# A gated recurrence, a long convolution and an MLP on eight cores: the turn into convolution phases by TensorE, and a new order of casts and loads

### What is the reference?

```python
hn = rmsnorm(x, norm_mix)
xr, gate, glu_v, glu_g = split(hn @ w_in, 4)              # 4 x 512
xr_c = causal_dwconv(xr, w4)                              # 4 taps
r, i = sigmoid(blockdiag(xr_c, w_r)), sigmoid(blockdiag(xr_c, w_i))
a = exp(-8 * r * softplus(-lam))
h = scan(h * a + sqrt(1 - a**2) * i * xr_c)               # along time
y_rnn = h * gelu(gate)
v = glu_v * sigmoid(glu_g)
y_conv = silu(layernorm(causal_dwconv(v, w31)))           # 31 taps
mix = concat([rmsnorm(y_rnn), rmsnorm(y_conv)])
x = x + mix @ w_out
x = x + square(relu(rmsnorm(x) @ w_up)) @ w_down          # 1024 -> 4096 -> 1024
y = rmsnorm(x, norm_final)                                # also: last rows of xr, v and h as states
```

### What was edited?

- The turn of the GLU output is done by 16 matmuls per chunk with 0/1 weights (`turnw`) into four PSUM banks, evacuated half by ScalarE and half by VectorE; the output of the convolution for chunk 0 is turned back in the same way (16 matmuls) straight into `mix`, and no longer passes through DRAM. The other chunks still do, with 4 transfers for a piece in place of 16.
- For jobs 0 to 5 the square, the root and the product run in pieces, and the scan with its carry in two halves; gates come ahead of the next prefix block's statistics.
- Half of the early `w_in` loads wait for prefix block 1; the casts of `w_up` and `w_dn` start after head block 2 has landed (but for one).
- Four of the eight `w_up` pieces are cast straight into the places where the first up projections read them, and are then stored to DRAM for the later chunks.
- Some work moves between engines: four weight folds to GpSimd, the squares of the conv output from GpSimd to ScalarE (S = 0) and from ScalarE to GpSimd (S = 1); the first chunk's MLP statistics move behind its first down tile.

```diff
+def job_parts(r):
+
+    return 2 if r <= NP else 1
...
+        def turn_w(i, q):
+
+            return turnw[:, 96 + 128 * i - 32 * q:224 + 128 * i - 32 * q]
...
-        tiles = t_statP(0) + t_xrP(0) + t_conv4(0) + t_statP(1) + t_xrP(1) + t_gates(0)
+        tiles = t_statP(0) + t_xrP(0) + t_conv4(0) + t_gates(0) + t_statP(1) + t_xrP(1)
...
+            def turn(c):
+                n = full_n(c) if c < NM - 1 else full_n(c) + HALO
+                for i in range(4):
+                    b = bank("tv", c, i)
+                    if i == 0:
+                        e.wait_ge(v_glu, 4 * c + 4)
+                    for q in range(4):
+                        ins = e.matmul(b[:, :n].rearrange("p (a b) -> p a b", a=4), lhsT=turn_w(i, q), rhs=V[:, :, q:n:4], start=(q == 0), stop=(q == 3))
+                    ins.then_inc(p_tv, 1)
+
+            def turn_back():
+
+                w = MCH[0][1] // 4
+                e.wait_ge(v_yc, 16)
+                for q in range(4):
+                    b = bank("tb", q)
+                    for i in range(4):
+                        ins = e.matmul(b[:, :4 * w].rearrange("p (a b) -> p a b", a=4), lhsT=turn_w(q, i), rhs=vyS[0][:, i:16:4, 0:w], start=(i == 0), stop=(i == 3))
+                    ins.then_inc(p_tb, 1)
 
...
+            def turn_copy(c, i):
+                w0, w = phase_cols(c)
+                e.wait_ge(p_tv, 4 * c + i + 1)
+                e.activation(out=VP[:, i:16:4, w0:w0 + w], in_=bank_of("tv", c, i)[:, :4 * w].rearrange("p (a b) -> p a b", a=4), func=AF.Copy).then_inc(a_tv, 1)
+
+            def back_copy(q):
+                n = MCH[0][1]
+                e.wait_ge(p_tb, q + 1)
+                e.activation(out=mix[:, 4:8, q:n:4], in_=bank_of("tb", q)[:, :n].rearrange("p (a b) -> p a b", a=4), func=AF.Copy).then_inc(a_tb, 1)
...
+                k = 4 // job_parts(r)
+                for h in range(job_parts(r)):
+                    e.wait_ge(g_a2, a2_no(r, k * h + k - 1))
+                    e.activation(out=mb[:, k * h:k * h + k, :n], in_=mb[:, k * h:k * h + k, :n], func=AF.Sqrt, scale=-1.0, bias=1.0).then_inc(a_sqrt, 1)
...
-                rstd_p(r + 1)
                 tables(SET_EXP)
                 if r == 0:
                     e.wait_ge(v_ini, 2)
                     e.wait_ge(v_sqp, 1)
                 for j in range(4):
                     gate_tanh(r, j)
+                tables(SET_LN)
                 for j in range(4):
                     exp_a(r, j)
-                if r == 1:
-                    fold_wb(4)
+                rstd_p(r + 1)
                 if r == 2:
-                    fold_wb(6)
-                    fold_wb(7)
                     square_h(0)
                     rstd_h(0)
                 sqrt_m(r)
-                if r == 1:
-                    fold_wb(5)
+            fold_wb(6)
+            fold_wb(7)
             for i in range(3):
...
                     gate_tanh(r, j)
+                square_h(i + 1)
                 for j in range(4):
                     gelu(i, j)
-                tables(SET_LN)
+                if i == 0:
+                    rstd_p(4)
+                rstd_h(i + 1)
+                for k in range(2):
+                    turn_copy(i, k)
                 for j in range(4):
                     exp_a(r, j)
-                if i == 0:
-                    rstd_p(4)
-                square_h(i + 1)
-                rstd_h(i + 1)
                 sqrt_m(r)
...
-                for o, n, s in phase_pieces(c):
-                    ins = e.scalar_tensor_tensor(out=VN[:, 4 * j:4 * j + 4, s:s + n // 4].rearrange("p q s -> p s q"),
-                                                 in0=tg[j % 2][:, o:o + n].rearrange("p (s q) -> p s q", q=4), scalar=1.0,
-                                                 in1=b[:, o:o + n].rearrange("p (s q) -> p s q", q=4), op0=ALU.add, op1=ALU.mult)
+                for o, n, s in v_pieces(c):
+                    ins = e.scalar_tensor_tensor(out=V[:, j, s:s + n], in0=tg[j % 2][:, o:o + n], scalar=1.0, in1=b[:, o:o + n],
+                                                 op0=ALU.add, op1=ALU.mult)
                 ins.then_inc(v_glu, 1)
...
             def cast_weights(k):
+
                 for _ in range(k):
                     i = casts[0]
-                    if i >= 16:
-                        return
                     casts[0] += 1
-                    if i < 8:
-                        e.dma_start(out=wup_b[i], in_=wup_d[i], max_dma_last_dim=16384).then_inc(d_cu, 16)
+                    if i < 4:
+                        e.dma_start(out=wup_b[4 + i], in_=wup_d[4 + i], max_dma_last_dim=16384).then_inc(d_cu, 16)
                     else:
-                        e.dma_start(out=wdn_b[i - 8], in_=wdn_d[i - 8], max_dma_last_dim=16384).then_inc(d_cd, 16)
+                        e.dma_start(out=wdn_b[i - 4], in_=wdn_d[i - 4], max_dma_last_dim=16384).then_inc(d_cd, 16)
+
+            def cast_wu(i):
+
+                e.dma_start(out=wu[i].rearrange("p a b -> p (a b)"), in_=wup_d[i], max_dma_last_dim=16384).then_inc(d_wq[i], 16)
+
+            def fold_wb(i):
+                e.wait_ge(d_wb[i], 16)
+                e.tensor_scalar(out=w_bcd[:, :, 512 * i:512 * (i + 1)], in0=wst_b[i].rearrange("p (a b) -> p a b", a=3), scalar1=cv(CV_GMIX + i),
+                                scalar2=None, op0=ALU.mult).then_inc(g_wb, 1)
 
...
+                for js in ([(0, 1), (1, 2), (2, 3), (3, 4)] if r <= NP else [(0, 4)]):
+                    e.wait_ge(a_exp, 4 * r + js[1])
+                    e.tensor_tensor(out=mb[:, js[0]:js[1], :n], in0=ta[:, js[0]:js[1], :n], in1=ta[:, js[0]:js[1], :n], op=ALU.mult).then_inc(g_a2, 1)
...
             tail_x(3)
             build_wph(0, 4)
-            cast_weights(2)
+            e.wait_ge(d_x[0], 32)
             for i in range(3):
                 r = i + EARLY
-                build_wph(4 + 4 * i, 7 + 4 * i)
                 cast_weights(2)
+                build_wph(4 + 4 * i, 6 + 4 * i)
                 square_a(r)
-                build_wph(7 + 4 * i, 8 + 4 * i)
-                cast_weights(2)
+                build_wph(6 + 4 * i, 8 + 4 * i)
+                cast_weights(1)
                 tail_x(r + 1)
             cast_weights(2)
             ln_sub(0)
-            for b in range(4):
-                square_yc0(b)
             e.wait_ge(p_glu, 8 * NM)
             for k in range(2):
                 e.dma_start(out=w_out[:, 4 * k:4 * k + 4, :].rearrange("p a b -> p (a b)"), in_=wout_d[:, k * 4096:(k + 1) * 4096],
                             max_dma_last_dim=4096).then_inc(d_wo, 16)
+            e.wait_ge(p_xrh, 4 * NM)
+            cast_wu(0)
+            e.wait_ge(p_gate, 4 * NM)
+            cast_wu(1)
             tail_x(6)
-            mix_c(0)
+            e.wait_ge(p_dw, 32)
+            cast_wu(2)
+            cast_wu(3)
             ln_sub(1)
             for c in range(NM):
                 n = MCH[c][1]
@@ -1413,6 +1517,12 @@
                     F = 32 * c + f
...
-            def turn(c):
-
-                col, w = phase_cols(c)
-                e.wait_ge(v_glu, 4 * c + 4)
-                for i in range(4):
-                    for q in range(4):
-                        e.dma_start(out=VP[32 * q:32 * q + 32, i:16:4, col:col + w],
-                                    in_=VN[32 * i:32 * i + 32, q:16:4, 0:w]).then_inc(d_vt, 16)
-
-            def spill_y(S, b):
+            def spill_y(S):
+
                 o, n = SUP[S]
-                e.wait_ge(v_yc, 16 * S + 4 * b + 4)
+                e.wait_ge(v_yc, 16 * S + 16)
                 for q in range(4):
-                    e.dma_start(out=yc_d.rearrange("(i c) (j q) s -> j q c i s", i=4, j=4)[b, q][:, :, o:o + n],
-                                in_=y_out(S, b)[32 * q:32 * q + 32]).then_inc(d_syc, 16)
+                    e.dma_start(out=yc_d[:, :, q, o:o + n].rearrange("j (i c) s -> c (j i) s", i=4), in_=y_tiles(S, 0, 16)[32 * q:32 * q + 32]).then_inc(d_syc, 16)
+
+            def keep_wu(i):
+                e.wait_ge(d_wq[i], 16)
+                e.dma_start(out=wup_b[i], in_=wu[i].rearrange("p a b -> p (a b)")).then_inc(d_wk[i], 16)
 
             def load_xr(c):
                 c0, n = MCH[c]
@@ -1476,19 +1580,18 @@
             def load_yc(c):
                 o = MCH[c][0] // 4
...
-            for i in (0, 4, 1, 5):
+            for i in (0, 4):
+                load_wb(i)
+            e.wait_ge(d_xp[1], 16)
+            for i in (1, 5):
                 load_wb(i)
...
+                    load_xr(0)
                 if i == 3:
                     e.wait_ge(v_hn, 16)
                     load_xh(4)
-                turn(i)
-                if i == 1:
-                    load_xr(0)
-                if i == 3:
                     load_xr(1)
                     load_gg(0)
...
-            e.wait_ge(d_cu, 128)
-            load_wu(0)
-            e.wait_ge(p_gate, 4 * NM)
-            load_wu(1)
-            for b in range(4):
```

(91 more changed lines are left out.)

319 lines of the change are left out of this document (169 added, 150 removed).

### What does the profiler show before the change?

One profiled execution on the slowest core, in us unless ns is written; L12 is line 12 of the kernel. 1 busy time (PEld: TensorE's weight loads), 2 busy tenths in 40 slices (PEclk: granted clock), 3 DMA queues, 4 the chain that ended last, 5 costly groups with the idle time before them and its releaser, 6 DMA issues.

```text
span 1009.9 us, 13455 instructions; the slowest of 8 cores (994.4 to 1009.9 us)
## 1 busy us (share of the span) xinstructions
PE 831.3 (82%) x4484; PEld 448.1 (44%) x4484; DVE 475.9 (47%) x647; ACT 424.1 (42%) x650; POOL 178.4 (18%) x124
## 2 busy tenths in 40 slices
PE   1676486843879958689699998999899998999995
PEld 0332143411436527355355554555455554555553
DVE  5267663833452764536432456225831357325213
ACT  2168634441536465387230562236430572314201
POOL 0111702423110440412200132001400022001100
PEclk9798697975979978798799999999999999999998
DMA  8953499995795949545925478245954379345252
GB/s 239 264 100 33 55 117 148 182 167 110 118 126 155 151 109 207 170 143 144 317 87 181 170 205 316 84 167 163 265 199 167 128 200 267 139 167 172 78 193 79
DMA packets 78146, 163.67 MB, mean 162 GB/s; under 512 B 29696, under 2 KB 62976, under 8 KB 65792
## 3 DMA queue, kind: packets, MB, share of 16 engines
q1 hardware_dynamic: 70416, 140.30, 45.9%
q0 software_dynamic: 7664, 22.51, 17.7%
HBM read 165.61 MB, written 34.25 MB: 198 GB/s over the span
## 4 chain that ended last, share of the span: by engine, by line
PE 58%; DMA 12%; DVE 10%; SPq 6%; ACT 6%; issue 5%; POOL 2%; DVEq 0%; ACTq 0%; POOLq 0%
PE ps L595 21%; PE ps L574 18%; DMA xall<-xT 6%; PE ps L380 5%; PE ps L477 5%; SPq L1451 4%; DVE ti L1009 4%; DMA xcb<-yc_spill 2%; PE ps L366 2%; SPq L1458 2%; PE ps L398 2%; DMA ti<-xT 1%; PE ps L436 1%; PE ps L417 1%; DVE ti L1003 1%
## 5 line engine op out<-in xcount | busy, mean ns | idle before, releaser
L595 PE MATMUL ps<-r 128*128 128x428 bf16 (+1 forms) x1280 | 236.6, 345 | 20.7 <-DVE r L1256 11.1
L574 PE MATMUL ps<-hn,r 128*128 128x428 bf16 (+1 forms) x1280 | 236.4, 344 | 3.6 <-ACT ta L672 3.3
L595 PEld LDWEIGHTS ps<-r 128*128 128x128 bf16 x1280 | 125.0, 98 | 129.5 <-issue 26.6
L574 PEld LDWEIGHTS ps<-hn,r 128*128 128x128 bf16 x1280 | 125.3, 98 | 109.4 <-issue 8.1
L1256 DVE TENSOR_TENSOR r<-r 128x428 bf16<-128x428 f32 (+1 forms) x120 | 81.7, 689 | 108.1 <-ACT r L913 107.9
L913 ACT ACTIVATE r<-ps 128x428 f32<-128x428 f32 (+1 forms) x160 | 81.6, 521 | 121.3 <-PE ps L574 104.3
L1415 POOL TENSOR_TENSOR r<-r 128x428 bf16<-128x428 f32 (+1 forms) x40 | 44.3, 1107 | 436.7 <-ACT r L913 436.7
L380 PE MATMUL ps<-hn,r 128*128 128x428 bf16 (+2 forms) x480 | 98.9, 364 | 15.6 <-DVE r L1053 8.8
L366 PE MATMUL ps<-xall,onesM 128*128 128x428 bf16 (+3 forms) x112 | 31.5, 442 | 60.2 <-ACT xall L644 26.3
L380 PEld LDWEIGHTS ps<-hn,r 128*128 128x128 bf16 x480 | 49.2, 103 | 60.9 <-issue 26.3
L477 PE MATMUL ps<-r 128*128 128x428 bf16 (+1 forms) x320 | 60.6, 351 | 7.6 <-POOL r L1368 7.6
(11 more groups left out here) (126 smaller groups left out, 904.9 us busy)
## 6 DMA issues: line engine op xcount, KB each, us to landing
r<-wup_b SPq DMA_DIRECT2D x40, 1024.0 KB, 7.2
r<-wdn_b SPq DMA_DIRECT2D x40, 1024.0 KB, 5.1
xall<-xT SPq DMA_DIRECT2D x8, 1712.0 KB, 20.9
wup_b<-w_up POOLq DMA_DIRECT2D x8, 1024.0 KB, 22.1
wdn_b<-w_dn POOLq DMA_DIRECT2D x8, 1024.0 KB, 17.5
r<-w_in_b SPq DMA_DIRECT2D x8, 768.0 KB, 24.8
yT<-xall SPq DMA_DIRECT2D x3, 1712.0 KB, 13.8
gg_spill<-r SPq DMA_DIRECT2D x4, 856.0 KB, 8.3
```

The source lines that it names most:

```text
L574: ins = e.matmul(b[:, :n], lhsT=wu[U % 4][:, k, mi * 128:(mi + 1) * 128], rhs=hn[:, k, :n], start=(k == 0), stop=(k == 7))
L595: ins = e.matmul(b[:, :n], lhsT=wd[U % 3][:, k, :], rhs=hT[:, k, :n], start=(k == 0), stop=(k == 31))
```

### How long did it take before?

| | before |
|---|---|
| median of 3 runs (lowest, highest) | 1015.74 us (1013.5, 1016.22) |
| the profiled execution's own time | 1011.49 us |
| its span, slowest core | 1009.9 us |
| TensorE busy | 831.3 us, 82%, 4484 matmuls |
| VectorE / ScalarE / GpSimd busy | 475.9 / 424.1 / 178.4 us |
| mean granted TensorE clock of that core | 0.919 |
| chain that ended last, by engine | PE 58%; DMA 12%; DVE 10%; SPq 6%; ACT 6%; issue 5%; POOL 2% |
| of it, the turn's issues on SyncE (L1451) | 4% |
| DMA packets | 78146, of which 29696 under 512 B |

### Faster or slower?

Change in run time: -1.2%.

The changed kernel takes 1002.63 us (median of 4 runs, 1002.18 to 1003.16) beside 1014.77 us: ratio 0.988, interval 0.9863 to 0.9897. It is faster by 12 us where 53 were forecast. The profiled execution took 1002.77 us, its slowest core spans 1000.1 us.

The account below looks back on a forecast made before the run. Ahead of the first up projection, single chains and transfers holding TensorE were taken as the bound, plus one wait just behind. Terms -5 -12 -15 -24 -12 -4 +14 = -58 us, taken as -54: 962 us, 8 in 10 between 938 and 990.

Parts of the forecast that it names:

- The price of a turning matmul: 80 matmuls turning and 16 turning back, priced at no more than 0.183 us each, 17.6 us, part in idle time.
- +14 us: Added cost of the turning matmuls, partly in idle time, and 24 evacuations on two busy engines: about +14 us.
- About -5 us: Input block ending a 24.34 us step gets its turn ahead of half the early weight loads: about -5 us.
- About -4 us a job: Prefix jobs: squares cut in four, root, product and scan in halves; about -4 us each for three jobs, -12 us summed.
- -15 us: Second head block's 39.17 us load competes with casts; with them waiting, about 22 us, so -15 us.
- -24 us: 24.2 us wait for reloaded conv input behind 32 small SyncE transfers; these gone and reload issued earlier: about -24 us.
- -12 us: Waits of 8.8 us (in-projection banks behind VectorE product) and 7.6 us (conv half of mix through DRAM) mostly go.
- "-4 us" at the first down projection: 9.60 us wait on a late GpSimd copy of reloaded output; four transfers replace sixteen: about -4 us.
- The strongest way to slower: Four casts into place start after the conv, delaying ninth to seventeenth up tiles: about 1,026 us; slower overall given 0.04.

### Why was the prediction wrong?

The direction was right and the size was not: 53 us were forecast and 12 us came. Two costs hold 23 of the 41 us that were missing: the turning matmuls cost twice what they were priced at, and weight folds that the change gives to GpSimd hold up VectorE. With the turn read contiguously (which turns the wrong columns and so measures the price alone) and the folds off GpSimd the kernel takes 984.7 us where the changed one takes 1008.3 us on the same chip.

The main cause of the 12 us is a balance. By the start of the four-tap conv of job 5, the first of the core's own chunks, the kernel is 26.5 us ahead. Of this, 12.8 us are there by job 4, from the input loads and the prefix jobs (the recurrence ahead of the core's own half). Most of the rest is the reload of the conv input, for which TensorE was idle 24.2 us before and is not now; a turn of 6.3 us and a wait for the third head block that is 9.2 us longer stand against it. Of the 31.8 us of new turning matmuls 19.2 us lie between the convs of jobs 5 and 6, where TensorE has little idle time; there 15 us are given back. And one of the prefix jobs, whose scans stand still beside GpSimd's folds, became 3.6 us longer instead of 4 us shorter.

- **The price of a turning matmul, taken as 0.183 us from an in-projection.** This is the largest term that was mis-sized: +14 us for all that was added, where 80 matmuls alone took 31.8 us. A matmul that reads every fourth column of a bfloat16 row costs 0.39 us for 428 columns, and 0.195 us when it reads them in one run (3.12 us for 16). It costs as much where the granted clock is 0.50 for half of the run (6.32 us for 16 of 432 columns), so a low clock is not the reason; a contiguous turn that ran half at that level took 4.25 us instead of 3.11. The kernel with the contiguous read took a ratio of 0.975 to before, the changed one 0.985 to 0.988. The price of a row was taken over to an instruction with the same width and another access pattern. The Trainium skill, SBUF — State Buffer, section Door 1: The DMA port swizzle, says that SBUF has lines of 16 bytes and gives full bandwidth as long as there are two accesses in each; by that rule this step of 8 bytes would be free. The trace does not agree for a moving operand: the step costs a factor of two, and the measurement decides.
- **"About -5 us" for the input block that gets its turn ahead of half the weight loads.** This came: TensorE's wait of 9.3 us in front of its statistics is down to under 1 us, and the conv of job 1 starts 6.9 us earlier (55.6 to 48.7 us), 1.1 us of it from job 0. How much of it the new order of gates and statistics gives was not taken apart.
- **"About -4 us a job" in the prefix.** The pieces did what was meant (the last square ends within 2 us of the last exponential, 4 us before), but from the conv of job 1 to that of job 2 it took 25.0 us after and 21.4 us before. One fold of 4.2 us on GpSimd held the scans (two took 5.09 us instead of 2.06), and the next held a carry copy of two columns, 4.04 us instead of 0.17. With the folds moved it took 19.4 us, 2 us less than before, which is half of the forecast. The failed step was one of reading: the diff names the engine of the folds, and the forecast left them out of the sum. The Trainium skill, SBUF — State Buffer, section Who interferes with whom, says that VectorE's second pair of ports is also GpSimd's, that a copy can use it, and that whichever of the two issues first keeps it for its whole instruction while the other stands still. The trace agrees: the copy was issued just behind the fold (57.08 us beside some 56.95) and ended within 0.02 us of it.
- **"-15 us" for the load of the second head block, 39.17 us long, with the casts out of its way.** The load got shorter than forecast, 8.4 us, and paid less: TensorE had waited only 5.9 us for it, and that is what went. A load's time was counted where the wait behind it bounds the gain. The third block's load, beside casts in both kernels, took 36 us in both (177.6 to some 213.9 us before, 162.4 to 198.6 us after). It starts 15 us earlier, but TensorE reaches the place 24.5 us earlier, so that the wait grew from 7.9 to 17.1 us. Holding the casts back further took most of that wait away and put a wait of up to 43 us in front of another load; the kernel then gained nothing over before (0.9992). A load freed in one place uncovered the next one, and the casts, moved once more, only moved the wait.
- **"-24 us" for the reload, as it stands behind the turn's transfers.** The size was right, the reason half. In the kernel before, with only the reload issued ahead of the second turn, the wait was still 19.6 us and the gain 0.3%: the reload stood 22.2 us in its issue and took 51.6 us to land, so its place behind the second turn was not what held it. Nor are the turn's small transfers needed for a slow reload: on four cores of the changed kernel, which has none, it stands 23.5 to 24.9 us in its issue and takes 34.7 to 34.9 us to land. It costs nothing there, as it is issued at 166 us instead of 239 us and lands 10 to 13 us ahead of its use. So what the changed kernel shows is that an earlier issue, with the turn's transfers gone, removes the wait; whether input blocks or casts slow the transfer most was not taken apart.
- **"-12 us" for two waits.** Both went (8.8 to none, 7.6 to 1.6 us); the waits for the squares of the conv output, now on ScalarE, grew from 3.1 to 8.0 us, and turning back takes 2.9 us.
- **"-4 us" at the first down projection.** The wait grew from 9.6 to 13.1 us. The spill of the second piece took 12.2 us to land instead of 3.6 us, with three loads of up weights issued just ahead of it, and the reload, four transfers where before had one, stood 6.9 us in SyncE's issue instead of 0.9 us; against that it landed in 6.7 us instead of 17.8 us. In sum it had landed 64 us after the first up matmul, as before (65 us), while TensorE reached the place after 56 us instead of 60 us. This chain hung on transfers and did not get shorter as TensorE got there earlier.
- **Nothing was expected of the later chunks.** They lost 2.2 us each between jobs 7 and 9. GpSimd's copy into `mix`, now with a strided write, takes 4.18 us instead of 3.44 us while VectorE's scans and last squares stand still, and the carry is copied twice. By the median of the eight cores TensorE waits 4.5 us instead of 3.4 in the middle one of these places, and the 36 matmuls behind it take 9.0 us instead of 8.0. On core 3 they take 8.38 us instead of 6.70, with a mean granted clock of 0.79 in that stretch instead of 1.00: the granted clock is at its 1.2 GHz level for the first part of it. With the copy as before a chunk took 1.2 us less, with the carry as before 1.0 us, but neither time moved clearly.
- **A wait that the forecast did not have.** Ahead of the first GLU matmul TensorE waits 13.8 us for two weight folds on VectorE, which stand behind the scans of a prefix job; before it waited 6.3 us there. So most of the 9.8 us that the kernel is ahead at the conv of job 3 is gone again (on core 3 this place is left behind at 118.7 us beside 121.5 us). With the folds off GpSimd it still waits 13.3 us.
- **The strongest way to slower** (casts into place that land too late for the up tiles) did not show: the wait in front of the up projections is 1.2 us in all.

What stays open: the other 18 of the 41 us were not taken away one by one. The third block's wait, the VectorE folds ahead of the first GLU matmul, the waits for the squares, the down projection and the later chunks are where the rows above show time lost; how much of the 18 us each holds is not shown.

### What carries over to other kernels?

When work moves from transfers to an engine, price it by the access pattern, not by the width: a strided moving operand cost twice here, and the same data would be contiguous if the producer wrote it so (at a price on VectorE, which before took 2.05 us for that write instead of 0.60). Before giving GpSimd a long fold or copy, look at what VectorE does in that window: here its scans, a copy and a square stood still beside them. Price a shorter load by the wait behind it (5.9 us here), not by its own length (39 us). And a load order that frees one block must say where the same bytes go next.

### What did the runs show of the hardware?

- Sixteen matmuls of 428 bf16 columns with a step of four elements in the moving operand: 6.27 us; contiguous: 3.12 us. With the step, 16 of 432 columns took 6.32 us although the granted clock was 0.50 to 0.52 from 147 to 150 us of a run from 145.07 to 151.39 us: here the strided ones cost the same at either of the two levels (1.2 and 2.4 GHz), while 16 contiguous ones took 3.11 us at the upper level and 4.25 us with the first 2 us at the lower (both costs taken away, core 3).
- VectorE's product into the GLU buffer, median: 2.05 us with the output interleaved by four, 0.60 us contiguous; all 24 of them 40.1 us before and 12.0 us after. Of this gain of 28 us of VectorE little can show in the time: in the kernel before TensorE waited 7.3 us in all for these products.
- The same fold of 1,536 columns takes 4.2 us on GpSimd, 1.8 us on VectorE and 1.6 us on ScalarE.
- SyncE stood in the one issue of a 400 KB reload for 22.2 us behind 16 small transfers, spills and two input blocks, and for 23.5 to 24.9 us behind two input blocks alone with none of the small transfers, casts running beside it both times.
